# RG-LRU output product placed among the pieces of the S5 scan, with one weight ring through three blocks

## The edit

The 32 blocks with the RG-LRU output weights leave `mix_branches` and run in `scan_and_project`, one block after another, with the pieces of the S5 scan's four channel blocks put in between (a new channel block every 7 units). Each result is multiplied by its gate and stored to a new scratch tensor `b_t`, which `mix_branches` loads again in place of the gate; this adds one store of 8 MB and moves the load of `gb_t`. The weights of all three blocks go through one ring of three slots (`WeightRing`), which is loaded six blocks ahead and goes on across the ends of the blocks; the high parts are made by ScalarE throughout, where before VectorE made both parts in `mix_branches`. The ring's buffers and those of the normalized input are kept over the three blocks, the latter to hold the RG-LRU output and then the S5 output; `front` loads the first quarter of the RG-LRU output near its end. The S5 constants have one buffer instead of two. In `mix_branches` the loops are unrolled, products and stores have two buffers each, gates three. In `front` the small parameter loads move from SyncE's queue to GpSimd's, and one transposing step of every second unit is placed a block later.

```diff
@@ -81,12 +81,55 @@
     return v.rearrange("(c p) -> p c", p=P)
 
 
+class WeightRing:
+
+
+    SLOTS = 3
+
+    def __init__(self, nc, d, cx):
+        sb = lambda n, t: cx.enter_context(nc.sbuf_tensor("ring_" + n, [P, self.SLOTS, KT, P], t))
+        sem = lambda n: cx.enter_context(nc.semaphore("ring_" + n))
+        self.nc, self.d = nc, d
+        self.raw, self.hi, self.lo = sb("raw", F32), sb("hi", F32R), sb("lo", F32R)
+        self.landed = [sem(f"landed{i}") for i in range(self.SLOTS)]
+        self.high, self.split, self.made = sem("high"), sem("split"), sem("made")
+        self.sources = []
+
+    def add(self, source):
+        self.sources.append(source)
+        return len(self.sources) - 1
+
+    def load(self, eng, j):
+        if j >= len(self.sources):
+            return
+        slot = j % self.SLOTS
+        if j >= self.SLOTS:
+            eng.wait_ge(self.split, j - self.SLOTS + 1)
+        eng.dma_start(self.raw[:, slot, :, :], self.sources[j]).then_inc(self.landed[slot], 16)
+
+    def split_high(self, act, j):
+        if j >= len(self.sources):
+            return
+        slot = j % self.SLOTS
+        act.wait_ge(self.landed[slot], 16 * (j // self.SLOTS + 1))
+        if j >= self.SLOTS:
+            act.wait_ge(self.made, j - self.SLOTS + 1)
+        self.nc.scalar.copy(self.hi[:, slot, :, :], self.raw[:, slot, :, :]).then_inc(self.high, 1)
+
+    def split_low(self, dve, j):
+        if j >= len(self.sources):
+            return
+        slot = j % self.SLOTS
+        dve.wait_ge(self.high, j + 1)
+        self.nc.vector.tensor_tensor(self.lo[:, slot, :, :], self.raw[:, slot, :, :], self.hi[:, slot, :, :].bitcast(F32), ALU.subtract).then_inc(self.split, 1)
...
+        for k, kind in blocks:
+            at_ = COLUMN_OF[kind] + channel(k) * P
+            ring.add(d["w_in"][0, :, at_:at_ + P].rearrange("(k p) n -> p k n", p=P))
+        hold["branch_b"] = len(blocks)
+        for n in range(UNITS):
+            at_ = n % LRU_BLOCKS * P
+            ring.add(d["w_lru_out"][0, :, at_:at_ + P].rearrange("(k p) n -> p k n", p=P))
+        hold["branch_a"] = len(blocks) + UNITS
+        for n in range(UNITS):
+            at_ = n % LRU_BLOCKS * P
+            ring.add(d["w_s5_out"][0].rearrange("(k p) (j m) -> p j k m", p=P, j=2)[:, :, :, at_:at_ + P])
+        made = ring.made
+        h_hi, h_lo = hold["h_hi"], hold["h_lo"]
...
+                    if k == UNITS - 2:
+                        sp.wait_ge(made, last_of_quarter[QUARTERS - 2] + 1)
+                        sp.wait_ge(y_sent, 32 * LRU_BLOCKS)
+                        for a, y in enumerate((h_hi, h_lo)):
+                            sp.dma_start(y[:, 0].bitcast(F32), d["yl_t"][a, :, 0:Q].rearrange("(k p) t -> p k t", p=P)).then_inc(hold["yl_in"][0], 16)
                     load_w(j0 + 2 * RING + 2)
                     load_w(j0 + 2 * RING + 3)
                     if (k, U) in index:
                         load_w(j0 + 2 * RING + 4)
                 store_gates(UNITS - 1)
                 store_y(UNITS - 1)
...
-                    project(k, GB)
                     if t is not None and k % 2 == 0:
                         turn(2 * t)
+                    project(k, GB)
...
+                root_mean(0)
+                root_mean(1)
+                with nc.allow_non_contiguous_dma(reason="one parameter a partition"):
+                    for k in range(CONV_WIDTH):
+                        pool.dma_start(par[:, k, :], columns(d["conv_w"][0, k], LRU_BLOCKS)).then_inc(par_in, 16)
+                    root_mean(2)
+                    for k, name in enumerate(PARAMS):
+                        pool.dma_start(par[:, CONV_WIDTH + k, :], columns(d[name][0], LRU_BLOCKS)).then_inc(par_in, 16)
+                    root_mean(3)
+                    for j, name in enumerate(("s5_lam_re", "s5_lam_im")):
+                        pool.dma_start(lam[:, j, :], d[name][0].rearrange("(q r) p -> (r p) q", r=2)).then_inc(loaded, 16)
...
-                    if t is not None and k % 2 == 1:
-                        take(2 * t)
...
+                    if t is not None and k % 2 == 0:
+                        take(2 * t)
...
+        HEAD, PERIOD, OUT, TURN = 2, 7, 5, 6
+
+        def at(m, delay):
+            b, rest = divmod(m - HEAD - delay, PERIOD)
+            return b if rest == 0 and 0 <= b < CBS else None
...
+                load_gate(0)
+                load_gate(1)
+                load_in(0)
+                load_u(0)
+                load_table(0)
+                load_out(0)
+                load_y(1)
+                for m in range(UNITS):
+                    load_gate(m + 2)
+                    ring.load(sp, first_block + m + 2 * ring.SLOTS)
+                    if m >= 1:
+                        store_b(m - 1)
+                    b = at(m, 1)
+                    if b is not None and b + 1 < CBS:
+                        load_in(b + 1)
+                        load_u(b + 1)
+                    b = at(m, OUT)
+                    if b is not None and b + 1 < CBS:
+                        load_table(b + 1)
+                    b = at(m, TURN)
+                    if b is not None and b + 1 < CBS:
+                        load_out(b + 1)
+                    b = at(m, TURN + 1)
+                    if b is not None:
+                        store_s(b)
+                    if m % DB == 0 and 2 <= m // DB + 1 < QUARTERS:
+                        load_y(m // DB + 1)
...
+                def branch_b(m):
+                    j, tq = first_block + m, m // DB
+                    slot = j % ring.SLOTS
+                    pe.wait_ge(ring.split, j + 1)
+                    pe.wait_ge(yl_in[tq % 2], 32 * (tq // 2 + 1))
+                    if m >= 2:
+                        pe.wait_ge(b_scaled, m - 1)
+                    for k in range(KT):
+                        last = matmul3(nc, ps_b[:, m % 2, :], ring.hi[:, slot, k, :], ring.lo[:, slot, k, :],
+                                       yl[0][:, tq % 2, k, :], yl[1][:, tq % 2, k, :], k == 0, k == KT - 1)
+                    last.then_inc(ring.made, 1)
...
+                def turn(b):
+                    for a in range(CTS):
+                        pe.wait_ge(y_ready, 4 * b + 2 * a + 2)
+                        for h in range(2):
+                            n = 4 * b + 2 * a + h
+                            if n >= 2:
+                                pe.wait_ge(low, n - 1)
+                            for t in range(4):
+                                last = nc.tensor.transpose(ps_t[:, n % 2, t, :], uy[:, a, (4 * h + t) * P:(4 * h + t + 1) * P], ident[:, :])
+                            last.then_inc(y_turned, 1)
+
+                for m in range(UNITS):
+                    branch_b(m)
+                    if at(m, 0) is not None:
+                        into_states(at(m, 0))
+                    if at(m, OUT) is not None:
+                        out_of_states(at(m, OUT))
+                    if at(m, TURN) is not None:
+                        turn(at(m, TURN))
...
+                for m in range(UNITS):
+                    ring.split_high(act, first_block + m + ring.SLOTS)
+                    if at(m, OUT) is not None:
+                        take_y(at(m, OUT))
+                    if at(m, TURN) is not None:
+                        take_high(at(m, TURN))
...
+                def scale_b(m):
+                    slot = m % SLOTS
+                    dve.wait_ge(ring.made, first_block + m + 1)
+                    dve.wait_ge(gb_in[slot], 16 * (m // SLOTS + 1))
+                    tt_(gb[:, slot, :], gb[:, slot, :], ps_b[:, m % 2, :], ALU.mult).then_inc(b_scaled, 1)
...
+                for m in range(UNITS):
+                    scale_b(m)
+                    ring.split_low(dve, first_block + m + ring.SLOTS)
+                    if at(m, 0) is not None:
+                        turn_back(at(m, 0))
+                    if at(m, 1) is not None:
+                        scan(at(m, 1))
+                    if at(m, 2) is not None:
+                        turn_forward(at(m, 2), 0)
+                    if at(m, 3) is not None:
+                        turn_forward(at(m, 3), 1)
+                    if at(m, TURN) is not None:
+                        take_low(at(m, TURN))
...
+                def load_s(tq):
+                    for a in range(2):
+                        sp.dma_start(ys[a][:, tq].bitcast(F32), d["ys_t"][a, :, tq * Q:(tq + 1) * Q].rearrange("(k p) t -> p k t", p=P)).then_inc(ys_in[tq % 2], 16)
+
+                def load_gate(n):
+                    if n >= UNITS:
+                        return
+                    slot, rows, toks = n % SLOTS, slice(n % DB * P, (n % DB + 1) * P), slice(n // DB * Q, (n // DB + 1) * Q)
+                    if n >= SLOTS:
+                        sp.wait_ge(mixed, n - SLOTS + 1)
+                    sp.dma_start(ga[:, slot, :], d["ga_t"][rows, toks]).then_inc(g_in[slot], 16)
```

(172 more changed lines are left out.)

397 lines of the change are left out of this document (165 added, 232 removed).

## What the kernel has to compute

```python
h = rms_norm(x, norm_mix[l])
proj = h @ w_in[l]                       # s5 in 512 | lru x 1024 | lru gate 1024 | gate_a 1024 | gate_b 1024
gate_a = jax.nn.sigmoid(...); gate_b = jax.nn.sigmoid(...)
y_s5 = s5_mixer(u_s5, ...)               # complex diagonal state space scan
z = jax.nn.gelu(y_s5) @ w_s5_out[l]      # 512 -> 2048
y_a = z[..., :d] * jax.nn.sigmoid(z[..., d:])
y_lru = rglru_mixer(x_lru, ...) * jax.nn.gelu(g_lru)
y_b = y_lru @ w_lru_out[l]               # 1024 -> 1024
x = x + (gate_a * y_a + gate_b * y_b) @ w_o[l]
x = x + hierarchical_moe(rms_norm(x, norm_ffn[l]), ...)
```

## The kernel as it stood

| what | us |
|---|---|
| median of 3 runs | 2921.5 (2919.51 to 2922.58) |
| the profiled execution | 2923.1, span 2921.3 |
| PE busy | 2455.0 (84%) |
| PEld busy | 1990.0 (68%) |
| DVE busy | 1668.4 (57%) |
| ACT busy | 1134.0 (39%) |
| POOL busy | 372.4 (13%) |
| PE clock granted, mean | 0.923 |

### Its profile

The page is one execution under the profiler, slowest core; times in us unless marked ns, Lnnn a source line. Parts: engine busy times, 40 slices in busy tenths (PEclk is TensorE's granted clock), DMA queues, the critical chain, the costliest instruction groups (busy, mean ns, idle before and its releaser), DMA issues. The chain is left out here.

```text
span 2921.3 us, 35003 instructions
## 1 busy us (share of the span) xinstructions
PE 2455.0 (84%) x11070; PEld 1990.0 (68%) x11071; DVE 1668.4 (57%) x1920; ACT 1134.0 (39%) x1207; POOL 372.4 (13%) x588
## 2 busy tenths in 40 slices
PE   6899999999999335988985999399999899998850
PEld 4677777777788224766864888377887677777640
DVE  4578678668655544655654121564354775657746
ACT  3566556546555111000001111254344664546622
POOL 1032324222300000000000000100000000000024
PEclk9999999999999667999987999699999999999975
DMA  5474565456553463677576564576657977778849
GB/s 113 135 180 127 141 171 149 144 148 167 145 164 109 126 173 145 202 237 250 173 232 194 180 199 153 212 284 244 230 203 276 331 285 269 260 286 324 303 185 351
DMA packets 497391, 598.87 MB, mean 205 GB/s; under 512 B 71520, under 2 KB 342880, under 8 KB 496288
## 3 DMA queue, kind: packets, MB, share of 16 engines
q1 hardware_dynamic: 439984, 398.63, 45.5%
q10 hardware_dynamic: 39264, 131.61, 11.5%
q0 software_dynamic: 18064, 67.64, 6.0%
HBM read 461.87 MB, written 135.93 MB: 205 GB/s over the span
## 5 line engine op out<-in xcount | busy, mean ns | idle before, releaser
L74 PE MATMUL a_ps<-a_h_hi,a_w_hi 128*128 128x512 f32 x1152 | 457.8, 397 | 4.6 <-DVE a_h_lo L649 3.7
L76 PE MATMUL a_ps<-a_h_hi,a_w_lo 128*128 128x512 f32 x1152 | 453.0, 393 | 0.0
L75 PE MATMUL a_ps<-a_h_lo,a_w_hi 128*128 128x512 f32 x1152 | 452.9, 393 | 0.0
L1989 DVE TENSOR_TENSOR w_in_lo<-w_in_raw,w_in_hi 128x2048 fp32r<-128x2048 f32 x128 | 287.5, 2288 | 55.9 <-ACT w_in_hi L1919 55.9
L655 DVE TENSOR_TENSOR a_w_lo<-a_raw,a_w_hi 128x1024 fp32r<-128x1024 f32 x144 | 176.7, 1231 | 246.6 <-ACT a_w_hi L450 246.4
L74 PEld LDWEIGHTS a_ps<-a_h_hi,a_w_hi 128*128 128x128 f32 x1152 | 219.6, 191 | 55.6 <-DVE a_h_lo L649 4.1
L1919 ACT CAST w_in_hi<-w_in_raw 128x2048 fp32r<-128x2048 f32 x128 | 237.5, 1906 | 43.9 <-PEq L1541 27.2
L76 PEld LDWEIGHTS a_ps<-a_h_hi,a_w_lo 128*128 128x128 f32 x1152 | 218.8, 190 | 47.1
L75 PEld LDWEIGHTS a_ps<-a_h_lo,a_w_hi 128*128 128x128 f32 x1152 | 219.4, 190 | 45.4
L74 PE MATMUL e_ps_g<-w_in_hi,e_xt_hi 128*128 (+1 forms) x384 | 160.5, 418 | 52.9 <-DVE w_in_lo L1989 41.7
L1227 ACT ACTIVATE m_gz<-m_ps_z 128x512 f32<-128x512 f32 x32 | 19.2, 600 | 367.6 <-PE m_ps_z L76 367.5
(11 more groups left out here) (374 smaller groups left out, 4834.5 us busy)
## 6 DMA issues: line engine op xcount, KB each, us to landing
a_raw<-in_w_in_dram SPq DMA_DIRECT2D x144, 512.0 KB, 4.3
w_in_raw<-in_expert_w_gate_dram SPq DMA_DIRECT2D x32, 2048.0 KB, 8.3
w_in_raw<-in_expert_w_up_dram SPq DMA_DIRECT2D x32, 2048.0 KB, 13.8
w_down_raw<-in_expert_w_down_dram ACTq DMA_DIRECT2D x31, 2048.0 KB, 13.2
y_slots<-e_y ACTq DMA_DIRECT2D x47, 512.0 KB, 5.4
m_raw<-in_w_s_out_dram SPq DMA_DIRECT2D x64, 256.0 KB, 4.7
m_raw<-in_w_lru_out_dram SPq DMA_DIRECT2D x32, 512.0 KB, 5.4
m_yl<-yl_t POOLq DMA_DIRECT2D x8, 2048.0 KB, 17.5
```

The source lines that it names most:

```text
L74: nc.tensor.matmul(out, l_hi, r_hi, start=start, stop=False)
L75: nc.tensor.matmul(out, l_hi, r_lo, start=False, stop=False)
L76: return nc.tensor.matmul(out, l_lo, r_hi, start=False, stop=stop)
L1989: tt_(lo[:, cols], raw[:, cols], hi[:, cols].bitcast(F32), ALU.subtract).then_inc(done, 1)
```

## Measured

Change in run time: -3.6%.

The kernel takes 2818.6 us after the change (median, 2816.49 to 2821.57) against 2922.0 us before, measured beside it: a ratio of 0.9642 with a 95% interval of 0.9627 to 0.9656, 103 us less. The prediction was 2757 us with a range up to 2805 us, so the direction held and the time lies 14 us outside the range, with 103 us gained where 165 us were forecast.

The account below looks back on a forecast made before the run. DMA at 456 us was taken to bound the stretch, just above TensorE's 439 us; with boundaries and first loads about 460 us instead of 623, less 3 to 5 us in the front, giving 2757 us, range 2718 to 2805 us.

Parts of the forecast that it names:

- The prediction's mechanism: Front's end to mixing's last matmul: products and scan matmuls in one almost unbroken TensorE stream, some 439 us of TensorE.
- The sum of the stretch: End of the front's products to mixing's last matmul: about 460 us after the change, 623 us before.
- The prediction's own terms: Whole kernel: stretch shrinks by 163 us, start of the front may give 3 to 5 us, nothing behind changes.
- scan stage with 32 product blocks: Scan stage: product blocks at 5.37 us each, plus about 95 us for scan matmuls with waits for transposes and splits.
- mixing stage, 32 product blocks: Mixing stage: product blocks in an almost unbroken stream at 5.37 us each, 172 us.
- DMA over TensorE's sum: Whole stretch: DMA needs 456 us against some 439 us of TensorE, 17 us more.
- the two block boundaries: Front to scan and scan to mixing: with the first loads they bring the stretch to about 460 us, within 4 us.
- The DMA term: Whole stretch: 134 MB at a ceiling near 294 GB/s, from 191 GB/s at share 0.65, takes 456 us.
- The front: Start of the front: small loads leaving SyncE's queue may give 3 to 5 us.
- The rival way to end slower: SyncE's strict queue order delays the weight ring: 10 us per block, stretch 735 us, kernel about 3033 us; slower 0.03.

## Looking back

### Why the direction was right and the gain too large

**The main cause of the gain is the overlap.** The kernel with the change takes 2818.6 us; with the scan's pieces moved behind the products, and everything else of the change kept, it takes 2935.5 us, 117 us more and above the 2921.7 us of the kernel before. In that serial kernel the products alone last 227 us and the scan alone 174 us, with TensorE busy for 76 us of the latter at a mean granted clock of 0.74 of full speed. Placed between the products the two last 283 us together, with TensorE busy for 255 us at a clock of 0.93. A part of the 117 us is waits that the scan's pieces hide: TensorE waited 38.1 us for the product with the gate when the products ran alone, and 13.3 us with the pieces between them. The prediction's mechanism, the products and the scan's matmuls in one almost unbroken stream of TensorE work, was right. The single weight ring, the unrolled loops and the splits by ScalarE did not gain by themselves: without the overlap the kernel is 14 us slower than before, about as much as a misplaced step in the front costs (below). Whether the overlap would gain as much without them was not run.

**The sum of the stretch was 52 us too small.** The prediction made 460 us of the stretch from the end of the front's products to the last matmul of the mixing stage (623 us before). It took 511.7 us, from TensorE's last work in the front at 954.3 us to 1466.0 us. Of the 62 us by which the whole time was missed, 52 lie here, 8 in the front, and 2 in the part behind. (The prediction's own terms, 163 us and 3 to 5 us taken off 2921.5 us, give 2754 to 2756 us and not 2757 us.)

| part | prediction | measured |
|---|---|---|
| front to scan, TensorE idle | within 4 us for both boundaries | 15.1 |
| scan stage with 32 product blocks | 172 + 95 = 267 | 282.7 |
| scan to mixing, TensorE idle | see above | 19.3 |
| mixing stage, 32 product blocks | 172 | 194.6 |
| DMA over TensorE's sum (456 - 439) | 17 | no separate time |
| sum | 460 | 511.7 |

**The step that failed is the two block boundaries, taken at 4 us and measured at 34.4 us.** It is the largest of the mis-sized terms. TensorE had nothing to do across them. At the first, TensorE's last gate matmuls are followed by one chain: two activation table loads and the functions of ScalarE, the scan and the products of VectorE until 965.1 us, the two stores of the RG-LRU output, their landing, and only then do all engines meet; the first product starts at 969.4 us. The weights of the first product were already split, and it could not start. The trace of before showed TensorE idle for 31.9 us at this place (950.3 to 982.2 us), and the prediction read all of it as a wait for the constants' load. But the engines met only at 964.7 us there: some 14 us of that wait were the same chain, which the change left alone. At the second boundary, 19.3 us, the engines met 11.4 us after the last product, when the scan's last stores had landed, and the load of the S5 output took the other 7.9 us. With this load issued already at the end of the scan stage 17.6 us were left, 12.9 of them until the engines met.

**Inside the stages the sum lacked most of the waits of products for their consumers.** It had some 15 us for the scan's transposes and splits, and nothing for the others. TensorE waited 13.9 us for the splits ahead of the transposes, 13.3 us for the product with the gate, and 12.0 us in the mixing stage for the mixed result, which VectorE held back for 22.0 us until earlier stores to `mix_t` had landed. Behind the longer waits the clock was at its lower level for a while, so they cost more than their length: in the 10 us around the two longest of the mixing stage the granted clock was 0.71 and 0.77 of full speed, and TensorE was busy for 182.5 us with matmuls that take 172 us at full clock. So the 22.6 us that this stage took above its 172 us are 12.0 us of waits and 10.6 us of slower matmuls, those behind the boundary among them. In the scan stage a part is a loop in SyncE's queue, where each gate load waits for a store that was issued one turn before it: six gate buffers instead of four shortened the stage from 282.7 to 272.0 us.

**The DMA term was a ceiling that isn't one.** The prediction took 294 GB/s, from one stretch's 191 GB/s at a share of 0.65, and 134 MB. The trace has 128 MB in this stretch. Averaged over a stage the rate for each unit of share did stay near the prediction's (270 GB/s at 0.90 in the mixing stage, 240 GB/s at 0.83 in the scan stage), but single stretches reached 389 GB/s (1059 to 1069 us). With 16.8 MB more, loaded into a buffer that nobody reads, the kernel took 29 us more (one execution), where a ceiling of 294 GB/s asks 57 us. So DMA was near its limit and neither the bound of the sum nor harmless. Moving the gate loads and the stores to GpSimd's queue did not help (ratio 0.9672 against 0.9642): the scan stage won 11 us, the next boundary lost 10 us, and why it did was not isolated. The Trainium skill (DMA: Bandwidth & Descriptors, section "Issuing engines are not separate DMA queues") says that transfers started by different engines run on the same 16 DMA engines and interleave, so that a second issuing engine saves only the issue time. The kernel's total agrees with it. The 11 us of the scan stage may have come from the wait loop, since that run also issued each store one unit earlier, and six gate buffers alone gave 10.7 us.

**The front was taken at 3 to 5 us of gain and lost 4 us.** (It ended at 954.3 us against 950.3 us before, and between 951.8 and 959.0 us in five more kernels that keep it, so it gained nothing, and the size of the loss isn't firm.) Its first product block starts at 28.1 us instead of 35.8 us; no run tells how much of this the small loads gave by leaving SyncE's queue. But the change also places a transposing step of every second unit one block earlier, and there it finds its input not yet normalized: TensorE waited 30.7 us for it in 8 waits, against 22.1 us before. With this step alone put back the kernel took 2802.3 us, ratio 0.9594 (0.9578 to 0.9610), which lies inside the predicted range, and TensorE left the front at 937.1 us instead of 954.3 us. The prediction did not price this step at all; it cost 16 us, the largest loss that was traced to one edit of the change.

**The rival way to end slower did not come.** The prediction's way to 3033 us had 10 us for each product block, through the strict order of the queue. Even with the scan's pieces moved behind the products, where nothing hides the queue's waits, a block took 227 / 32 = 7.1 us.

**What stays open:** whether the mixing stage's waits for the mixed result come from stores that land late under a nearly full DMA or from the result's having only two buffers, how the 16 us of the front's step split between waits and clock, and how much of the first boundary could be filled, which no run tried.

### What to carry to other kernels

Work from a neighbouring stage placed between the pieces of a latency-bound stage can hide much of it, here 118 of the 174 us that the scan took alone: ask for the sum of what both take alone and what they take together (401 and 283 us here). A gap at a stage boundary has to be read step by step, first what the last unit's chain behind the last matmul takes until its stores have landed, then what the next stage loads; loading ahead shortens only the second. A block that is moved earlier by one position must be checked against the time at which its input is ready, because a few us of wait, eight times over, cost 16 us in a stage where TensorE is otherwise busy.

### What the hardware showed unexpectedly

The issue of a load can itself block. SyncE's issue of a 2 MB load of the experts' weights is 0.37 us long in the median. But with the scan's pieces behind the products, where a 2 MB load stood behind several other loads and the DMA share was above 1 (974 to 985 us), its issue took 9.86 us (at 975.02 us) and that of the gate load behind it 5.59 us, so everything later in that queue is late by this time.

```profile
974.54 0.44 SPq L1019 DMA_DIRECT2D h_hi<-yl_t  x1
975.02 9.86 SPq L1019 DMA_DIRECT2D h_lo<-yl_t  x1
984.93 5.59 SPq L1027 DMA_DIRECT2D s_gb<-gb_t  x1
```

After 15.1 us without work, TensorE's first products ran at the lower of its two levels (1.2 GHz): starts 0.43 us apart (969.97, 970.40, 970.82 us, after the change) instead of 0.225 us, until about 975 us. A boundary of 15 us thus costs some 2 to 3 us more behind it. The Trainium skill (TensorE: Matmul & The Clock Gate, section "What's actually happening") says that a monitor gates the array's clock by how busy the engine has been, and the rows here agree.

```profile
969.97 0.63 PE L75 MATMUL s_ps_b<-h_lo,ring_hi 128*128 128x512 f32 x1
970.40 0.63 PE L76 MATMUL s_ps_b<-h_hi,ring_lo 128*128 128x512 f32 x1
970.82 0.63 PE L74 MATMUL s_ps_b<-h_hi,ring_hi 128*128 128x512 f32 x1
```
